# Smaller first key pieces, a split warm-up, two more raw places and a moved pooling product in a decoder layer on eight cores

**Profiler page.** The page is one execution under the profiler, slowest core; times in us unless marked ns, Lnnn a source line. Parts: engine busy times, 40 slices in busy tenths (PEclk is TensorE's granted clock), DMA queues, the critical chain, the costliest instruction groups (busy, mean ns, idle before and its releaser), DMA issues.

```text
span 291.2 us, 3938 instructions; the slowest of 8 cores (286.9 to 291.2 us)
## 1 busy us (share of the span) xinstructions
PE 276.5 (95%) x1391; PEld 223.5 (77%) x1391; DVE 239.9 (82%) x373; ACT 189.5 (65%) x301; POOL 11.7 (4%) x17
## 2 busy tenths in 40 slices
PE   8399999999999998998999999999999999999992
PEld 8378888979999974686566687876788888888782
DVE  0279986998597797998978868999998989889884
ACT  2489826427557446679575585795975956968733
POOL 0001200000000073000000000000000000000000
PEclk9879999999999999999999999999999999999998
DMA  6999950049405999930495069999999999998301
GB/s 124 302 326 334 316 200 6 1 127 285 203 2 143 263 340 351 359 132 3 82 358 209 2 156 300 336 291 304 346 334 322 333 353 316 342 353 330 133 0 72
DMA packets 19826, 66.17 MB, mean 227 GB/s; under 512 B 2592, under 2 KB 2912, under 8 KB 19680
## 3 DMA queue, kind: packets, MB, share of 16 engines
q1 hardware_dynamic: 19520, 65.66, 69.2%
q10 hardware_dynamic: 288, 0.27, 0.5%
HBM read 65.40 MB, written 0.52 MB: 226 GB/s over the span
## 4 chain that ended last, share of the span: by engine, by line
PE 78%; DVE 11%; ACT 4%; DMA 4%; issue 2%; ACTq 0%; DVEq 0%
PE ps L1217 16%; PE ps L1219 15%; PE ps L1218 15%; PE ps L1455 6%; PE ps L1486 4%; DMA cols_sb<-cols 4%; PE ps L1263 3%; PE ps L1265 3%; PE ps L1271 3%; PE ps L1416 3%; DVE cmp_in L854 3%; PE ps L1498 2%; PE ps L1316 2%; DVE w_lo L387 2%; PE ps L1500 2%
## 5 line engine op out<-in xcount | busy, mean ns | idle before, releaser
L387 DVE TENSOR_TENSOR w_lo<-w_raw,w_hi 128x1024 fp32r<-128x1024 f32 x92 | 107.8, 1217 | 3.4 <-ACT w_hi L563 3.2
L563 ACT ACTIVATE w_hi<-w_raw 128x1024 fp32r<-128x1024 f32 x92 | 91.6, 1054 | 6.7 <-PE ps L1219 3.5
L1217 PE MATMUL ps<-w_hi,hTh 128*128 128x512 f32 (+1 forms) x68 | 26.2, 385 | 0.3 <-DVE hTl L1164 0.3
L1217 PE MATMUL ps<-w_hi,x1Th 128*128 128x512 f32 x64 | 26.3, 410 | 0.0
L667 ACT ACTIVATE prob<-prob,shift 128x1024 f32<-128x1024 f32 (+2 forms) x24 | 18.4, 769 | 11.8 <-DVE shift L926 7.4
L1218 PE MATMUL ps<-w_lo,hTh 128*128 128x512 f32 (+1 forms) x68 | 25.8, 380 | 0.0
L1219 PE MATMUL ps<-w_hi,hTl 128*128 128x512 f32 (+1 forms) x68 | 25.8, 379 | 0.0
L1219 PE MATMUL ps<-w_hi,x1Tl 128*128 128x512 f32 x64 | 25.3, 396 | 0.0
L1218 PE MATMUL ps<-w_lo,x1Th 128*128 128x512 f32 x64 | 25.3, 395 | 0.0
L563 ACT ACTIVATE pth<-ps 128x512 fp32r<-128x512 f32 (+1 forms) x28 | 16.5, 597 | 11.1 <-PE ps L1486 10.8
L1455 PE MATMUL ps<-w_raw,own_f 128*128 128x512 f32 x48 | 22.3, 594 | 1.0 <-DVE top L900 1.0
(11 more groups left out here) (221 smaller groups left out, 602.3 us busy)
## 6 DMA issues: line engine op xcount, KB each, us to landing
w_raw<-w_panels SPq DMA_DIRECT2D x104, 512.0 KB, 15.6
x_raw<-x_t SPq DMA_DIRECT2D x7, 512.0 KB, 11.2
w_v_raw<-w_v SPq DMA_DIRECT2D x4, 280.0 KB, 11.3
w_ka_raw<-w_k SPq DMA_DIRECT2D x4, 256.0 KB, 11.1
w_kb_raw<-w_k SPq DMA_DIRECT2D x4, 256.0 KB, 14.0
w<-w SPq DMA_DIRECT2D x1, 1024.0 KB, 7.1
mask_sb<-mask SPq DMA_DIRECT2D x1, 608.0 KB, 12.4
xo<-x_own SPq DMA_DIRECT2D x1, 512.0 KB, 8.7
```

Source lines behind the costliest of these rows:

```text
L387: eng.tensor_tensor(lo_of(n)[:, j], raw_of(n)[:, j], hi_of(n)[:, hi_at(n, j)].bitcast(F32), ALU.subtract).then_inc(lo_done, 1)
L563: return nc.scalar.activation(dst, src, ACT.Copy)
L1217: nc.tensor.matmul(dst, a_hi, b_hi, start=first, stop=False, skip_group_check=True)
```

**Timings so far.**

| | before |
|---|---|
| time, median of 3 | 294.71 us (293.11 to 312.04) |
| profiled execution | 292.98 us, of which the span of its slowest core is 291.2 us |
| span and mean granted TensorE clock, core 1 (profiled) | 291.2 us, 0.983 |
| core 3 | 286.9 us, 0.999 |
| core 4 | 287.7 us, 0.999 |
| core 5 | 290.3 us, 0.991 |
| busy share on core 1: PE, DVE, ACT, POOL | 95%, 82%, 65%, 4% |
| moved by DMA on core 1 | 66.17 MB, mean 227 GB/s |
| chain that ended last, by engine | PE 78%, DVE 11%, ACT 4%, DMA 4% |

**Reference program.**

```python
def rmsnorm(x, g):
    return x * rsqrt(mean(x * x, axis=-1, keepdims=True) + EPS) * g

def reference(...):
    for l in range(DEPTH):                      # DEPTH = 1, S = 1024, D = 1024, all float32
        proj = rmsnorm(x, norm1_g[l]) @ w_in[l] # queries, keys and values of three branches, gates, pool, merge
        ...
        k_cmp = compress_kv(k_c, cmp_pe[l, 0], cmp_w1[l, 0], cmp_w2[l, 0])
        v_cmp = compress_kv(v_c, cmp_pe[l, 1], cmp_w1[l, 1], cmp_w2[l, 1])
        # compressed, selected (blocks of 64) and window (512) attention, 8 heads in 2 groups, each softmax gated
        a = nsa_attention(q, k_cmp, v_cmp, k_s, v_s, k_w, v_w, nsa_gates) @ w_attn_proj[l]
        # trailing means over 2, 4, 8, 16 tokens minus the token, times w_pool per group, times pool_scale
        b = pool_mixer(u_pool, w_pool[l], pool_scale[l]) @ w_pool_proj[l]
        x = x + (merge[..., 0, :] * a + merge[..., 1, :] * b) @ w_out[l]
        h = rmsnorm(x, norm2_g[l])
        x = x + square(relu(h @ w_ff1[l])) @ w_ff2[l]      # 1024 -> 4096 -> 1024
    return rmsnorm(x, final_g)
```

**Patch.**

- The first quarters of both key panels are cut into two pieces by k: piece 0 (k = 0) and piece 4 (k = 1). The first queue asks for piece 0 of PKA, then for both halves of x at k = 0. ScalarE's queue carries the column table first, then the two small pieces of PKB and PKA.
- ScalarE and VectorE split the first key piece without waiting for the column table. TensorE does the PKB product of k = 0 right after that of PKA. For the other k the order of products within PKA changes: all high by high, then low by high.
- The warm-up has 15 products instead of 24, then 2 more when the first key piece has landed and 2 more when the first x piece has.
- The pooling product writes another bank (3), and comes after the second turn of the first group instead of ahead of the turns; its two halves of rounding go into the turns' loop on ScalarE and VectorE. One merge quarter moves ahead of the turns in its place. VectorE's split of the last PM quarter comes ahead of a mask step.
- Two raw places more (seven) hold feed-forward panels PF+1 and PF+2 as soon as the last product of the heads is done; from PF+3 on a panel waits for the one seven before it instead of five. The loads of the first two panels come in panel order. Several small buffers move to other addresses, and some semaphores are joined.

```diff
@@ -44,7 +44,7 @@
...
-WARM_UP = 24
+WARM_UP = 15
...
 KCOLS = 2 * P
+HALF_OF_0 = 4
...
-ORDER = [(n, j) for n in range(PM + 4) for j in range(4)] + \
+KEY_ORDER = [(PKA, 0), (PKB, 0), (PKA, HALF_OF_0), (PKA, 1), (PKA, 2), (PKA, 3), (PKB, HALF_OF_0), (PKB, 1), (PKB, 2), (PKB, 3)]
+ORDER = KEY_ORDER + [(n, j) for n in range(PV, PM + 4) for j in range(4)] + \
         [(PAB + h, j) for h, j in MIX_ORDER] + [(PO + h, j) for h, j in OUT_ORDER] + \
         FIRST_UPS + [(n, j) for n in range(PF + 2, N_PAN) for j in range(4)]
...
-    return 1 if n == PQ else (n - PU) % 5
+
+    if n <= PF:
+        return 1 if n == PQ else (n - PU) % 5
+    return n - PF + 4 if n <= PF + 2 else raw_slot(n - 7)
...
+def part_of(n, j):
+
+    if n <= PKB and j in (0, HALF_OF_0):
+        return 0, slice(j // 4 * KCOLS, (j // 4 + 1) * KCOLS)
+    return j, slice(0, panel_cols(n))
...
@@ -229,6 +238,10 @@
         assert cursor[0] <= end, cursor[0] - end
...
+
         sq = at("sq", [P, 2, S], QH_AT)
         sq_acc = at("sq_acc", [P, S], RSTD_ROW_AT)
...
+        pooled = at("pooled", [P, 4, P], YL_AT)
         u_low = at("u_low", [P, 4, OWN], PTH_AT)
         o_low = at("o_low", [HD, GR, P], RSTD_ROW_AT)
...
-            op(hi_of(n)[:, hi_at(n, j)], raw_of(n)[:, j]).then_inc(hi_done, 1)
+            q, w = part_of(n, j)
+            op(hi_of(n)[:, hi_at(n, q), w], raw_of(n)[:, q, w]).then_inc(hi_done, 1)
...
@@ -479,26 +499,32 @@
...
                 elif n >= PAB:
-                    wait_quarter_free(sp, n - 5, j)
+                    if n <= PF:
+                        wait_quarter_free(sp, n - 5, j)
+                    elif n <= PF + 2:
+                        sp.wait_ge(pv_mm, GROUPS * NB)
+                    else:
+                        wait_quarter_free(sp, n - 7, j)
                 sp.dma_start(raw_of(n)[:, j], panel_src(n, j)).then_inc(raw_ld[raw_slot(n)][j], 16)
             load_early(PKA, 0)
+            load_x(0)
             load_x(1)
             load_x(2)
             for j in range(1, 4):
                 load_x(2 * j + 1)
                 load_early(PKA, j)
                 load_x(2 * j + 2)
-            for j in range(4):
+            for j in (HALF_OF_0, 1, 2, 3):
                 load_early(PKB, j)
-            sp.dma_start(ident[:], ident_in).then_inc(ident_ld, 16)
-            sp.dma_start(pe_sb[:], pe_in).then_inc(pe_ld, 16)
+            sp.dma_start(ident[:], ident_in).then_inc(tables_ld, 16)
+            sp.dma_start(pe_sb[:], pe_in).then_inc(tables_ld, 16)
...
             sp.dma_start(w2[:], w2_in).then_inc(w2_ld, 16)
-            sp.dma_start(w_pool[:], w_pool_in).then_inc(w_pool_ld, 16)
...
-            for n, j in ORDER[ORDER.index((PM + 1, 0)):]:
+            for n, j in ORDER[ORDER.index((PM + 1, 0)):ORDER.index((PF, 0))] + \
+                    [(n, j) for n in range(PF, N_PAN) for j in range(4)]:
...
                 load_quarter(n, j)
-                if (n, j) == FIRST_UPS[-1]:
+                if (n, j) == (PF + 3, 3):
...
-            k, tokens = PIECES[0]
-            nc.scalar.dma_start(x_raw[:, k, tokens], x_t[:, k, tokens]).then_inc(x_ld[0], 16)
             nc.scalar.dma_start(cols[:], cols_in).then_inc(cols_ld, 16)
+            for n, j in ((PKB, 0), (PKA, HALF_OF_0)):
+                q, w = part_of(n, j)
+                nc.scalar.dma_start(raw_of(n)[:, q, w], panel_src(n, j)).then_inc(early_ld[n][j], 16)
             act.wait_ge(ones_set, 1)
             nc.scalar.activation(act_junk[:], ones[:, 0:1], ACT.Sqrt)
+            split_mine([(PKA, 0)])
             act.wait_ge(cols_ld, 16)
-            split_mine([(PKA, 0)])
-            for i in range(len(PIECES)):
-                if i >= 3 and i % 2:
+            piece(0)
+            piece(1)
+            split_mine([(PKB, 0)])
+            square(0)
+            square(1)
+            split_mine([(PKA, HALF_OF_0)])
+            for i in range(2, len(PIECES)):
+                if i % 2:
                     split_mine([(PKA, i // 2)])
                 piece(i)
                 square(i)
-            split_mine(panel(PKB))
+            split_mine([(PKB, j) for j in (HALF_OF_0, 1, 2, 3)])
...
-            act.wait_ge(y_mm, 1)
-            for g in range(4):
-                nc.scalar.activation(yh[:, g], ps[:, 4, g * P:(g + 1) * P], ACT.Copy,
-                                     scale=cols[:, C_PSC + g:C_PSC + g + 1]).then_inc(y_hi_done, 1)
...
             mixers = ORDER[ORDER.index((PAB, 0)):ORDER.index((PO, 0))]
             for i in range(NB):
                 probs_hi(0, i)
+                if i == 3:
+                    pooled_hi()
                 if i == 7:
...
+            los([(PKA, 0)])
             dve.wait_ge(cols_ld, 16)
-            los([(PKA, 0)])
             piece(0)
             piece(1)
+            los([(PKB, 0), (PKA, HALF_OF_0)])
...
-            los(panel(PKB)[:2])
+            los([(PKB, HALF_OF_0), (PKB, 1)])
             add_square(KT - 1)
-            los(panel(PKB)[2:])
...
-            for h in range(3):
+            for h in range(GR):
                 los(panel(PM)[h:h + 1])
                 slc_masked(h)
-            slc_masked(3)
...
-            los(panel(PM)[3:])
...
-            for g in range(4):
-                dve.wait_ge(y_hi_done, 4)
-                dve.scalar_tensor_tensor(yl[:, g], ps[:, 4, g * P:(g + 1) * P], cols[:, C_PSC + g:C_PSC + g + 1],
...
             mixers = ORDER[ORDER.index((PAB, 0)):ORDER.index((PO, 0))]
             for i in range(NB):
                 probs_lo(0, i)
+                if i == 4:
+                    pooled_lo()
...
-            for _ in range(WARM_UP):
-                nc.tensor.matmul(ps[:, 6, 0:P], ones[:], ones[:], start=True, stop=True)
-            for k in range(KT):
...
                 j, s = divmod(k, 2)
-                if s == 0:
-                    wait_quarter(PKA, j)
-                parts = [(i, slice(i * P, (i + 1) * P)) for i in range(2)]
+                for i in range(2):
+                    ins = nc.tensor.matmul(ps[:, 2 * i + c], pan(tile_of(PKA), PKA, j, s, slice(i * P, (i + 1) * P), KCOLS),
+                                           tokens_of[:, k, c * HALF:(c + 1) * HALF], start=first, stop=last,
+                                           skip_group_check=True)
...
+            warm_up(WARM_UP)
+            pe.wait_ge(early_ld[PKA][0], 16)
+            warm_up(2)
+            pe.wait_ge(x_ld[0], 16)
+            warm_up(2)
+            pe.wait_ge(hi_done, split_count(PKA, 0))
+            for c in range(2):
+                pe.wait_ge(x_hi_done, c + 1)
+                keys_a(0, c, hi_of, x_hi, True, False)
+                if c == 0:
+                    wait_quarter(PKA, 0)
+                keys_a(0, c, lo_of, x_hi, False, False)
+            for c in range(2):
+                pe.wait_ge(x_lo_done, c + 1)
+                keys_a(0, c, hi_of, x_lo, False, False)
+            wait_quarter(PKB, 0)
+            keys_b(0)
+            for k in range(1, KT):
+                j, s = divmod(k, 2)
+                if k == 1:
+                    wait_quarter(PKA, HALF_OF_0)
+                elif s == 0:
+                    wait_quarter(PKA, j)
+                pe.wait_ge(x_hi_done, k + 2)
+                for tile_of in (hi_of, lo_of):
+                    for c in range(2):
+                        keys_a(k, c, tile_of, x_hi, False, False)
+                pe.wait_ge(x_lo_done, k + 2)
                 for c in range(2):
-                    src = slice(c * HALF, (c + 1) * HALF)
...
+                    last = keys_a(k, c, hi_of, x_lo, False, k == KT - 1)
                 if s == 1:
                     last.then_inc(ka_mm, 1)
-            for k in range(KT):
+            for k in range(1, KT):
...
+                if k == 1:
+                    wait_quarter(PKB, HALF_OF_0)
+                elif s == 0:
                     wait_quarter(PKB, j)
...
-                for c in range(2):
...
+                last = keys_b(k)
...
             def slc_scores(h):
                 if h > GR:
                     pe.wait_ge(slc_top, h - 1)
+                    pe.wait_ge(y_lo_done, 4)
...
             def pooling_product():
-                pe.wait_ge(w_pool_ld, 16)
                 pe.wait_ge(pooled_done, 1)
                 for g in range(4):
-                    last = nc.tensor.matmul(ps[:, 4, g * P:(g + 1) * P], w_pool[:, g], pooled[:, g], start=True, stop=True)
+                    last = nc.tensor.matmul(ps[:, Y_BANK, g * P:(g + 1) * P], w_pool[:, g], pooled[:, g], start=True, stop=True)
...
                     pe.wait_ge(win_ready, 2 * GR * (g + 1))
                 if B >= TURN_BUFS:
                     pe.wait_ge(pt_lo, B - TURN_BUFS + 1)
-                elif B == 2:
-                    pe.wait_ge(y_lo_done, 4)
...
                 merge_quarter(2 * g + 1, 0)
                 if g == 0:
-                    pooling_product()
+                    merge_quarter(1, 1)
                 for i in range(NB):
                     turn(g, i)
```

(87 more changed lines are left out.)

9 lines of the change are left out of this document (5 added, 4 removed).

**Forecast.** The prediction took the kernel to wait first for data, then for TensorE, with VectorE and ScalarE also full in the keys. Minus 4, 2, 0.7 and 0.3, plus 1.5, made 5.5 us less: 289.2 us, range 285.3 to 293.6.

**Outcome.** Run time went down by 1.2%.

The kernel takes 290.1 us after the change (median of 6, lowest 289.32) and 294.57 us before (median of 6), 4.5 us apart. The ratio of comparable executions is 0.9881, with a 95% interval of 0.9855 to 0.9907: about 3.5 us or 1.2% faster. In some executions one die or both run at a lower clock for a long stretch (over 320 us at worst, with either kernel); the ratios leave these executions out, and experiments that had too few others have no ratio and are read by their stages.

A forecast was written before the change was run, and what follows sets the result against it.

The forecast's parts named there:

- The first product near 9 us, minus 4 us: At the kernel's start: smaller first pieces and an early column table bring the first real product from 13.04 to near 9 us.
- An earlier start should move the whole pipeline forward: In the keys: TensorE, VectorE and ScalarE are all full after the start, so starting earlier moves everything behind it forward.
- The giveback: In the keys: plus 1.5 us, as tokens of later k arrive no faster and ScalarE and VectorE have no slack.
- The clock gives 2 us on the slowest core: Early stretch at half clock: short warm-up groups may keep the clock up, gaining up to 2.7 us, counted as 2.
- The pooling product, minus 0.7: In the middle: TensorE's 0.84 us wait for GpSimd's pooled tile goes, but turns behind it wait for VectorE anyway; minus 0.7.
- The two raw places, minus 0.3: Feed-forward part: panels are fetched earlier, but TensorE is already full there; minus 0.3 us as insurance against late panels.
- The way to a slower kernel: Warm-up ends near 5.5 us, clock drops on every core, TensorE stalls in every k of the keys: about 298 us; slower 0.05.

**Why the prediction was right in the time and wrong in the sum.**

The forecast was 289.2 us, 5.5 us less than before; the kernel took 290.1 us, by the ratio of comparable executions 3.5 us less. The time lies within the range, but the terms of the sum do not stand as they were given: the start was put at 4.5 us (4 and 2 less 1.5) and gave about 1, the middle and the feed-forward part were put at 1.0 us together and gave about 2 on average. That these errors partly cancelled is luck.

**The main cause of the measured outcome.** The change gives four small gains. The earlier start is worth about 1 us: 1.1 us where the compression (the stage behind the keys) begins, 0.6 us by the mean spans and 1.3 us by the ratios (0.9926 with the old start put back alone, 0.9881 with the new one; their intervals overlap). VectorE's split of one quarter ahead of a mask step is worth 0.85 us, since TensorE then waits 0.2 instead of 1.0 us for the window maximum. The moved pooling product is worth 0.9 us on a core where no panel is late, 0.5 us on average. The two raw places, with their order of loads, are worth 0.6 us on average and up to 2.1 us on the core that runs out of panels. Together that is about 3 us, and the mean span of the eight cores fell by 2.8 us; the moved buffers and joined semaphores were not tried alone. The start, meant to be the largest, is mostly absorbed: the first product came 3.0 us earlier (7.7 instead of 10.7 us), the compression 1.1 us.

**"The first product near 9 us, minus 4 us": right on the slowest core.** It came at 8.94 us there, after 13.04 us on the slowest core before. The key split no longer waits for the column table, and the table landed in 2.8 to 3.6 us instead of 7.1 to 10.4 us; these parts of the start were not tried one by one. On the mean of the cores the gain is 3.0 us; core 1 of the kernel before had been an especially late one.

**"An earlier start should move the whole pipeline forward", less 1.5 us: this step failed.** The prediction saw that VectorE and ScalarE had no slack in the keys and still let TensorE's gain through. They hardly began earlier. ScalarE's split of the tokens for k = 1 began at 11.7 us on average instead of 12.0 us, because the second half of the tokens for k = 0 is split only at 9.2 us, when it has landed; VectorE ended its last split of tokens at 31.7 instead of 32.0 us. Behind that split for k = 1 the compression follows at a nearly fixed distance on every core, 48.9 us in the old order and 48.2 us in the new one. So the 1.1 us are 0.4 us of earlier tokens and 0.7 us of a shorter stretch behind them, whatever TensorE's first product does.

What keeps the stretch from being shorter is VectorE. In the old order it waited 0.38 us for the root of the column sums. In the new order TensorE has the sums 1.7 us earlier, and the reciprocal stands behind VectorE's splits; TensorE then waits 0.5 to 0.9 us for a split before the last query quarters, on every core, which it did not do before. On core 5 of the changed kernel:

```profile
PE ps L1260 <- DVE w_lo L404: 0.8, 1, 0.8
```

When six additions of squares on VectorE were made short, that wait was gone and the changed kernel's compression began 47.1 us behind the split for k = 1 instead of 48.2 us, at 58.35 us; the kernel before, with the same cut, began it at 60.5 us, 2.2 us later instead of 1.1. So more than half of the 1.9 us absorbed between the first product and the compression is shown to be VectorE's work. The rest goes with TensorE's wait for the second half of the first tokens (0.3 to 2.9 us), and was not tried by itself. The giveback was 1.9 us from the 3.0 us, and not 1.5 us from 6.

**"The clock gives 2 us on the slowest core": too large.** The stretch at half clock (a granted clock of 0.50 from 13.0 to 18.5 us) cost core 1 of the kernel before 1.0 us: from its first product to the column sums it took 27.3 us, the other cores 26.2 to 26.3 us. With the old start put back core 1 lost about as much (27.4 us, the others 26.2 to 26.3). The cores at full clock wait for splits in that stretch (0.5 us for one of them on core 3), so they have less to gain from it. Nor did the new start end it everywhere: over the first 20 us the mean granted clock was 0.91 on two cores (before: 0.83 on one and 0.91 on three). The 4.3 us between the fastest and the slowest core, from which the prediction argued, were for 3.2 us a later first product (13.0 against 9.8 us).

**"The pooling product, minus 0.7": near, by half another part.** The wait of 0.84 us for GpSimd's pooled tile is gone. What the prediction did not name is the early split beside it, which alone is worth 0.85 us. And it did not see that panels could come late here: on three cores of eight the turns took 52.6 to 54.3 us against 51.7 us, because a mixer quarter had not landed (on one of them a wait of 2.44 us on ScalarE, 0.98 us of it at once on TensorE). That these late quarters come from the earlier turns is argued from the profiles, where the kernel before and the one with the pooling product put back show 52.6 to 53.0 us on all cores; how often they occur is open.

**"The two raw places, minus 0.3": right in kind, too small.** TensorE was called full in that stage because core 1 was. Three other cores of the same execution were not: they took 76.6 to 77.5 us from the first to the last turn of the hidden values, against 75.2 us. With five places put back alone it was 75.4 to 77.2 us, with seven it was 75.3 to 75.4 us on every core.

**The way to a slower kernel** (the clock drops on every core and TensorE stalls in every k) did not come about: TensorE waited for the tokens of k = 0, up to 2.9 us on one core, and by less than 0.5 us in the later k; the clock fell on two cores of eight.

**What to carry to other kernels.**

When a first transfer is made to land earlier, follow the engine that has the least slack afterwards, and ask when its first full piece of work arrives: TensorE's start moved by 3.0 us and ScalarE's and VectorE's splits by 0.3 to 0.4. Look at all cores before calling a stage full, since a buffer more can be worth nothing on the core that is shown and 2 us on its neighbour. And when engines feed each other in order, a split that waits for its panel holds up all that stands behind it in the same queue.

**What the runs showed of the hardware that was not expected.**

- A table of 11 KB took 7.1 to 10.4 us to land on the eight cores when it was asked for behind a 256 KB transfer in ScalarE's queue, and 2.8 to 3.6 us when it was first in the same queue.
- The first landings differ by core and execution: the split of the second half of the first tokens began at 7.7 to 10.9 us on the eight cores of one execution. With the old start, the first product came at 9.8 to 13.0 us. These differences were not made up later: the four cores of the changed kernel whose split for k = 1 began last (11.9 to 13.1 us) were its four slowest at the end (285.8 to 289.9 us, with late panels adding to it), and the other four ended at 284.1 to 284.7 us.
- With all 16 DMA engines full the core got 330 to 331 GB/s in the feed-forward part, less than the 366 GB/s that TensorE at full clock would use there by the estimate from 272 products in 60 us.
